# Rotary embedding: the product with a constant matrix replaced by ScalarE copies of exchanged half heads

## The diff under test

The matrix and its nine products go. ScalarE copies each quarter of 32 partitions of the bank to its neighbour's place in a new buffer of two, ahead of the copy to `raw`, which releases the bank. The column that holds the signs is given as scale to the sine activation. VectorE multiplies the new buffer by the sines right behind the multiply by the cosines, and the weights are split after both.

```diff
+        swapped = [flat2(MT[:, :, :])[:, 512 * i:512 * i + 512] for i in range(2)]
...
-        rot, tri = pflat[:, 3072:3200], pflat[:, 3200:3328]
+        half_sign, tri = pflat[:, 3072:3073], pflat[:, 3200:3328]
...
-            def turned(i):
-
-                if i == 0:
-                    eng.wait_ge(late_loaded, 16 * n_late)
-                eng.wait_ge(*emptied_at(("rope", i)))
-                ps = open_bank(eng, ("rot", i))
-                n = S if i in SHARED else 2 * S
-                mm(ps[:, 0:n], rot, raw[i % 2][:, 0:n], start=True, stop=True).then_inc(*fills(("rot", i)))
...
             for i, c0 in ropes.items():
                 columns(("rope", i), [rows8(w_ab, c0, CW)])
-                turned(i - 1)
...
-            wide("vm", 0, 0, w_ab, o_vm, mid=inside_values)
+            wide("vm", 0, 0, w_ab, o_vm, mid=compressed_scores)
...
+            def swap_halves(i, ps, n, scale):
+
+                for q in range(4):
+                    act(swapped[i % 2][32 * q:32 * q + 32, 0:n], ps[32 * (q ^ 1):32 * (q ^ 1) + 32, 0:n], ACT.Copy, scale=scale)
+
...
             act(raw[0][:, 0:S], ps[:, 0:S], ACT.Copy).then_inc(se_done, 1)
             eng.wait_ge(se_done, own(se_done))
+            swap_halves(0, ps, S, 1.0)
...
-            act(sin, ang, ACT.Sin).then_inc(se_done, 1)
+            eng.wait_ge(late_loaded, 16 * n_late)
+            act(sin, ang, ACT.Sin, scale=half_sign).then_inc(se_done, 1)
...
-                copy_out(("rope", i), raw[i % 2][:, 0:n], n, scale=HD ** -0.5 if i in (1, 2, 5, 6) else 1.0)
+                scale = HD ** -0.5 if i in (1, 2, 5, 6) else 1.0
+                swap_halves(i, banks[items[("rope", i)][0]], n, scale)
+                copy_out(("rope", i), raw[i % 2][:, 0:n], n, scale=scale)
...
-                split_for(("rot", i))
-                eng.wait_ge(*filled_at(("rot", i)))
-                ps = banks[items[("rot", i)][0]]
-                tt(part(spare), part(ps), sin.unsqueeze(1).to_broadcast([P, nc_, S]), ALU.mult).then_inc(*empties(("rot", i)))
-                eng.wait_ge(*emptied_at(("rot", i)))
+                tt(part(spare), part(swapped[i % 2]), sin.unsqueeze(1).to_broadcast([P, nc_, S]), ALU.mult).then_inc(ve_done, 1)
+                eng.wait_ge(ve_done, own(ve_done))
+                if i < len(dsts) - 1:
+                    split_for(("rope", i + 1))
+                else:
+                    split_upto(wide_split["vm", 0, 0, 1] + 1)
...
-    turn = np.where((c == p - 32) & (c % HD < 32), -1.0, 0.0) + ((c == p + 32) & (c % HD >= 32))
+    signs = np.broadcast_to(np.where(p % HD < 32, -1.0, 1.0), (P, P))
...
-    late = [turn, p >= c, later[:, 0], later[:, 1, P:], table]
+    late = [signs, p >= c, later[:, 0], later[:, 1, P:], table]
```

More of the change, by code:

```diff
@@ L891, in _ @@
                     turn_values(("rope", i - 1), ("v", i - 1), VT[i - 4])
+                if i == 5:
+                    eng.wait_ge(late_loaded, 16 * n_late)
                 if i in (5, 6):
@@ L909, in compressed_scores @@
                     last.then_inc(*fills(("cl", par)))
-            def inside_values():
-                turned(len(ropes))
-                compressed_scores()
-            wide("vm", 0, 0, w_ab, o_vm, mid=inside_values)
+            wide("vm", 0, 0, w_ab, o_vm, mid=compressed_scores)
             def full_qk(i):
```

## What the kernel has to compute

```python
def rope(x, positions):
    half = x.shape[-1] // 2
    inv_freq = ROPE_THETA ** (-jnp.arange(half, dtype=jnp.float32) / half)
    ang = positions.astype(jnp.float32)[..., None] * inv_freq
    cos = jnp.cos(ang)[:, :, None, :]
    sin = jnp.sin(ang)[:, :, None, :]
    x1 = x[..., :half].astype(jnp.float32)
    x2 = x[..., half:].astype(jnp.float32)
    return jnp.concatenate([x1 * cos - x2 * sin, x2 * cos + x1 * sin], axis=-1).astype(x.dtype)

proj = x @ w_in
...
qa = rope(heads(qa, NSA_HEADS), positions)
kc = rope(heads(kc, NSA_KV_HEADS), positions)
ksl = rope(heads(ksl, NSA_KV_HEADS), positions)
kw = rope(heads(kw, NSA_KV_HEADS), positions)
...
o_b = moba_attention(rope(heads(qm, MOBA_HEADS), positions),
                     rope(heads(km, MOBA_HEADS), positions), heads(vm, MOBA_HEADS))
```

## Baseline

| | |
|---|---|
| time, median of 3 runs (lowest, highest) | 1369.62 us (1369.6, 1370.35) |
| span of the profiled execution | 1371.0 us |
| TensorE busy | 1334.5 us, 97% |
| VectorE busy | 1067.8 us, 78% |
| ScalarE busy | 666.4 us, 49% |
| the stage of the change, start of the first rotary product to the end of its last multiply by sines | 675.2 to 738.6 us |
| one ScalarE copy, bank to SBUF, 128 partitions x 256 | 387 ns |
| one ScalarE copy, bank to SBUF, 64 partitions x 256 | 380 ns |
| one compression product (32 products of TensorE) | 3.52 us |
| group 2 to 8 of the projection start at | 677.6, 684.5, 691.1, 697.5, 707.4, 717.6, 724.4 us |
| first part of the value projection starts at | 731.5 us |
| compressed scores, start | 737.9 us |

### Profiler output for the unedited kernel

How to read it: one execution, slowest core, us unless ns; L and a number is a source line. 1 busy time by engine, 2 the same in 40 slices (tenths; PEclk the granted TensorE clock), 3 DMA queues, 4 the chain that set the end, 5 groups by cost and what they waited for, 6 DMA issues and landing times.

```text
span 1371.0 us, 22833 instructions
## 1 busy us (share of the span) xinstructions
PE 1334.5 (97%) x9190; PEld 1201.5 (88%) x9190; DVE 1067.8 (78%) x1395; ACT 666.4 (49%) x907; POOL 61.2 (4%) x90
## 2 busy tenths in 40 slices
PE   6999999998999999999999999999999999999997
PEld 6999899997999999998898689888889978988886
DVE  6887698677887889768877887687887568768786
ACT  3534464444433375444312855566651276556663
POOL 1020100003000000000200400000000000000000
PEclk9999999999999999999999999999999999999999
DMA  8544644554454543543764043798865514478792
GB/s 270 154 154 155 225 163 157 187 176 138 126 183 148 190 154 124 185 164 124 235 188 141 8 150 118 257 304 277 298 224 185 185 32 153 134 257 304 264 313 79
DMA packets 195064, 249.66 MB, mean 182 GB/s; under 512 B 5850, under 2 KB 168922, under 8 KB 194960
## 3 DMA queue, kind: packets, MB, share of 16 engines
q1 hardware_dynamic: 189200, 227.66, 50.6%
q0 software_dynamic: 5072, 18.73, 3.8%
q10 hardware_dynamic: 688, 1.82, 0.3%
HBM read 246.09 MB, written 2.10 MB: 181 GB/s over the span
## 4 chain that ended last, share of the span: by engine, by line
PE 82%; DVE 13%; ACT 1%; issue 1%; DMA 1%; POOL 1%; SPq 0%; DVEq 0%; ACTq 0%; POOLq 0%
PE bank L531 39%; PE bank L1179 8%; PE bank L563 7%; PE bank L1238 5%; PE bank L1216 4%; PE bank L790 4%; DVE wL L2116 3%; PE bank L617 2%; DVE proj L2294 1%; PE bank L665 1%; DVE wH L2114 1%; PE bank L1084 1%; PE bank L686 1%; PE bank L1260 1%; DMA ring<-in_w_in 1%
## 5 line engine op out<-in xcount | busy, mean ns | idle before, releaser
L531 PE MATMUL bank<-hH,wH 128*128 128x256 f32 x1624 | 466.8, 287 | 4.0 <-DVE wL L2116 3.8
L531 PE MATMUL bank<-hL,wH 128*128 128x256 f32 x1624 | 460.3, 283 | 0.0
L531 PE MATMUL bank<-hH,wL 128*128 128x256 f32 x1488 | 421.7, 283 | 0.0
L2116 DVE TENSOR_TENSOR wL<-ring,wH 128x2048 fp32r<-128x2048 f32 x156 | 356.9, 2291 | 40.8 <-ACT wH L1940 23.1
L531 PEld LDWEIGHTS bank<-hH,wH 128*128 128x128 f32 x1624 | 312.3, 192 | 12.1 <-DVE wL L2116 5.9
L531 PEld LDWEIGHTS bank<-hL,wH 128*128 128x128 f32 x1624 | 312.4, 192 | 0.8 <-issue 0.2
L531 PEld LDWEIGHTS bank<-hH,wL 128*128 128x128 f32 x1488 | 286.3, 192 | 0.0
L1940 ACT ACTIVATE wH<-ring 128x2048 fp32r<-128x2048 f32 x53 | 101.8, 1921 | 15.1 <-PE bank L563 10.1
L1624 ACT ACTIVATE big<-bank 128x512 f32<-128x512 f32 x40 | 23.9, 598 | 112.4 <-PE bank L531 112.3
L1667 ACT ACTIVATE wH<-ring 128x2048 fp32r<-128x2048 f32 x36 | 68.7, 1908 | 0.1
L2294 DVE SCALAR_TENSOR_TENSOR proj<-convs,PC,proj 128x256 f32<-128x256 f32 x120 | 58.1, 484 | 4.0
(11 more groups left out here) (518 smaller groups left out, 2571.7 us busy)
## 6 DMA issues: line engine op xcount, KB each, us to landing
ring<-in_w_gate SPq DMA_DIRECT2D x40, 1024.0 KB, 5.1
ring<-in_w_in SPq DMA_DIRECT2D x34, 1024.0 KB, 5.5
ring<-in_moe_w_down SPq DMA_DIRECT2D x29, 1024.0 KB, 6.3
ring<-in_moe_w_gate SPq DMA_DIRECT2D x27, 512.0 KB, 4.8
ring<-in_moe_w_up SPq DMA_DIRECT2D x27, 512.0 KB, 5.8
ring<-in_sb_w_in SPq DMA_DIRECT2D x9, 1024.0 KB, 5.1
ring<-in_w_out SPq DMA_DIRECT2D x8, 1024.0 KB, 5.1
ring<-in_ab_w_in SPq DMA_DIRECT2D x8, 1024.0 KB, 5.9
```

Source lines behind the costliest of these rows:

```text
L531: last = mm(ps[:, m * CW:m * CW + (width if token_major else S)], a, b, start=k == 0 and i == 0, stop=k == KT - 1 and i == 2)
L2116: tt(low, raw_w, high, ALU.subtract).then_inc(split_ready, 1)
```

## On the chip

New time over old: 1.0019, so close to no change.

The changed kernel took 1373.40 us (median of 20 runs, 1370.94 to 1376.96) against 1370.12 us (20 runs, 1368.19 to 1373.26) for the kernel before. The medians lie 3.3 us apart. The measured ratio of the two kernels is 1.0019 (2.6 us) with a 95% interval of 1.0011 to 1.0026, so the kernel became slower by 1.5 to 3.6 us. The profiled execution has a span of 1370.6 us.

The account below looks back on a forecast made before the run. It took TensorE's gapless chain to bound the stage: 6.0 us of rotary products removed, set against a 2.0 us later start and waits for the 8.1 us path, sum about zero; so 1369.9 us, range 1367.5 to 1372.5.

Parts of the forecast that it names:

- What leaves the chain: TensorE's chain in this stage: removing six long and two short rotary products takes away 6 x 0.86 + 2 x 0.43 = 6.0 us.
- The longer path: From filled bank to next split weights: four more copies, both multiplies, then the split, 8.1 us against 5.75 us other TensorE work.
- the gain of up to 1 us: ScalarE's copies in this stage: if they overlap at their ends, 0.1 us each, up to 1 us is gained.
- The start: Serial stage start: four swaps at 0.39 us and one multiply make the second key group start about 2.0 us later.
- That TensorE runs without gaps in this stage: Kernel before: the chain alternates 5.75 us of projection products with rotary products of 0.86 or 0.43 us, without gaps.
- The price of the products behind a wait: Projection groups in this stage: 5.75 us of products each, with no half clock counted behind TensorE's new waits.
- the sum is about zero: Stage up to the compressed scores: lateness cancels through compression cover and removed rotary products; scores start at 737.9 against 737.85.
- the forecast starts of the groups: Groups behind the second key group (679.5) start at 686.3, 693.5 and 699.5, 2.0 to 2.4 us late.
- a further half-clock stretch: TensorE's new waits: products take 0.43 instead of 0.23 us, kernel near 1373 us; slower by over 0.2% had chance 0.13.

## Looking back

### Why the prediction was wrong

It said 1369.9 us, 1367.5 to 1372.5, most likely within 0.2% of the kernel before. The kernel took 1373.4 us, outside the range; the ratio to the kernel before is 1.0019 (interval 1.0011 to 1.0026), so it became slower by a small but clear amount.

**The main cause of the measured outcome** is the place of the swaps. Four ScalarE copies (2.4 us) and VectorE's second multiply (0.7 us) stand between a filled bank and the split of the next weights. That path grew from 6.6 to 8.2 us, while the work that TensorE has beside it fell from 7.5 to 5.8 us with the rotary products; at the start of the stage the same additions make the first split 2.1 us later. So TensorE waits 4.0, 2.5, 1.3 and 0.4 us where it had one wait of 1.5 us, and the products behind the first two waits ran in part at half clock. With the same swaps done after the copy that VectorE needs, and the split put back ahead of the sine multiply, the kernel took 1366.2 us, 0.9969 of before (0.9957 to 0.9982). With the swaps left out and all else in its place, so that the rotary embedding isn't computed, it took 1367.7 us, 0.9981 of before.

Below, the way to the scores is the distance from ScalarE's first copy of group 0 to the start of the compressed scores: 69.46 us before, 73.44 us after.

**What leaves the chain: right.** The forecast was 6.0 us for the rotary products; in the trace before, the eight products between group 2 and the scores take 6.02 us. The kernel with the swaps off the path gained 4.5 us of the way to the scores; most of the rest went to two waits that it had behind group 2 (0.39 and 0.58 us) and to products that, behind a wait, don't overlap with those before them.

**The longer path: right.** The forecast was 8.1 us from a filled bank to split weights; for group 2 it was 8.24 us to the start of group 4, with swaps at 0.60 us each. The four copies of one bank didn't overlap at their ends (0.59 us long, 0.60 us apart), so the gain of up to 1 us that the prediction held possible from such an overlap didn't come. The Trainium skill, "ScalarE: Activation LUTs", section "What ACT_TABLE_LOAD costs", gives 186 ns + 0.833 ns per element for an activation on a tile of 128 partitions, from which an estimate for 512 elements is 613 ns. The trace has 0.60 us and agrees.

**The start: right.** Group 2 was forecast 2.0 us late and came 2.1 us late.

**That TensorE runs without gaps in this stage: wrong by one wait.** The trace before has one of 1.5 us ahead of group 2, and group 2 took 6.01 us behind it where the other groups took 5.75 to 5.83.

**The price of the products behind a wait: the step that failed.** The prediction went from one projection group of 48 products to the next with 5.75 us for each, also behind the new waits, and had the delay cancel by the scores ("the sum is about zero"). It was +3.98 us, and +3.95 us in a second pair of traces (73.42 against 69.47 us). The waits themselves were about right in sum: the forecast starts of the groups imply some 4.4 us of them behind group 2, and 4.23 us were measured. From the start of group 2 to that of group 4 the forecast had 14.0 us; it was 15.75 us, and 14.29 us in a kernel in which throwaway products filled the waits ahead of groups 2 and 4.

Of the difference 3.0 us are half clock: the wait of 4.0 us and that of 2.5 us were each followed by a stretch at 0.50 of the clock, and the 48 products behind them took 7.51 us instead of 6.01. With the waits filled they took 6.03 and 6.01 us (in one trace) beside the same ScalarE and VectorE work, which shows that the empty waits brought the half clock and that the copies don't disturb the products. Most of the remaining 0.7 us is that a group behind a wait takes 6.01 us and not 5.75 even at full clock.

The prediction named a further half-clock stretch, but only as what could make the kernel end clearly slower, near 1373 us, and its sum has nothing for it. Two came, in both traces of the changed kernel. The trace before had shown this price, though in the first block: TensorE waited 4.10 us there, and the clock behind it was 0.50. TensorE's timeline and two windows of the kernel before (the granted clock is the third number from the end):

```profile
340.74 3.74 PE L463 MATMUL bank<-early,work 128*128 128x128 f32 x16 [4.10 <-DVE work L2152]
...
340.00:342.00 2.00, 1.26 (x7) 1.29 (x8) 0.89 (x2) 1.54 (x4) 0.00 (x0) 0.75 1.10 395
342.00:344.00 2.00, 1.93 (x10) 1.53 (x9) 0.46 (x1) 0.70 (x2) 0.00 (x0) 0.50 0.26 104
```

All eight traces (two of each kernel and one of each of the four variants) have this wait, 4.09 to 4.11 us, and half clock at it or within 1.3 us behind it. The group starts that the prediction gave imply a wait of over 3 us ahead of group 2, so this should have moved the centre. The Trainium skill, "TensorE: Matmul & The Clock Gate", section "What's actually happening", says that "the default state is throttled, and activity releases the throttle"; full clock behind filled waits and half clock behind empty ones agree with that.

**How much of the time each part is.** The timed difference, 2.6 us by the ratio, is more than the stage. By two traces of each kernel, the changed one starts the stage 2.6 us earlier on average, needs 4.0 us more up to the scores, about the same behind them, and 0.4 us more in the rest: together +1.7 us, inside the timed interval of 1.5 to 3.6 us. The part ahead of the stage comes from half clock near 150 us in both traces before and in neither after, and its cause stays open. Behind the scores the second part of the value projection took 7.04 and 7.08 us in the changed kernel; the kernel before had 8.31 in one execution and 5.68 in the other. How often each comes in either kernel stays open too, two traces of each being too few.

The clock's share of the loss is shown in the stage and not in the timed runs: with throwaway products in the two waits the kernel took 1372.3 us, ratio 1.0016 (1.0008 to 1.0025), which can't be told from 1.0019. In its trace the way to the scores was only 1.45 us shorter than in the changed kernel, as a stretch of half clock came at group 6 instead (7.28 us against 5.8).

### What to carry to other kernels

When work moves from a full engine to an idle one, add up the path from the last result of the full engine to the next thing that it waits for, and compare it with the work that it has in between: here 8.2 us against 5.8. The work that is moved away was itself part of that cover, here 1.7 us of 7.5. Put the new work behind the signal on which that path depends, and keep what feeds the full engine (the weight split) ahead of all that nobody waits for. Where waits of some microseconds on TensorE are forecast, put the price of the clock into the centre of the estimate: here 1.5 us for each of two.

### What was not expected of the hardware

- The length of a wait alone didn't tell whether the clock fell. Waits of 4.00, 3.48 and 2.50 us (the last one always two groups behind one of the others) were followed by 0.50 of the clock; waits of 2.47, 1.98 and 1.49 us in other kernels were not. No run has the wait of 2.50 us without a longer one ahead of it, so what that one adds stays open. Behind the wait of 2.50 us the first 12 products still ran at full rate and the clock fell at 693.8 us, 1.5 us after the work had begun again.
- With throwaway products in the waits, and no idle time of TensorE over 0.65 us in the 30 us ahead of group 6, the clock fell in that group, behind a compression product of 32 products of 45 columns; in the seven traces of the other kernels it stayed at 1.00 there.
- A copy of 32 partitions costs what one of 128 does: 0.60 us for 512 columns and 0.38 us for 256, four in a row starting 0.60 us apart. Exchanging the quarters of a bank by ScalarE thus costs four full copies.
- The sine activation grew from 0.42 to 0.51 us when its scale became a column of SBUF instead of a constant. The Trainium skill, "ScalarE: Activation LUTs", section "What ACT_TABLE_LOAD costs", has about 93 ns for each such operand; the trace agrees.
